# Expert retrieval on one core: query chunks 2 to 7 as plain float32 beside the first expert rows, an earlier hand-back of one weight slot, and a second gate loaded in four steps

### Which function is being tuned?

```python
def peer_ffn(x, w_q, sub_keys, expert_u, expert_v):   # x: rmsnorm of the residual
    ...
        qh = (x_blk @ w_q).reshape(tc, PEER_HEADS, 2, PEER_HALF)        # 8 heads x 2 halves x 128
        scores = jnp.einsum('thpc,hpnc->thpn', qh, skf)                 # 128 keys a half
        s_top, i_top = lax.top_k(scores, PEER_TOPK)                     # 16 a half
        cand = s_top[:, :, 0, :, None] + s_top[:, :, 1, None, :]
        ...
        u = expert_u[e_idx]                                             # 128 experts a token
        v = expert_v[e_idx]
        a = jax.nn.gelu(jnp.einsum('td,thkd->thk', x_blk, u), approximate=False)
        return jnp.einsum('thk,thkd->td', g * a, v)
# second block, layer 0, for the 256 latent and the 256 context tokens:
#   b_gate, c_gate, u = split(h @ conv_w_in); short convolution; @ conv_w_out; feed-forward
```

### What was edited?

Query chunks 0 and 1 stay split; chunk 0 goes alone, and the scores of head 0 follow it, then chunk 1 with the scores of head 1. Chunks 2 to 5 become plain float32 products behind that, and chunks 6 and 7 plain products between the rows, as do the scores of most heads; their two weight chunks get buffers of their own outside the ring. The gathers wait for chunk 1 instead of chunks 5 and 7. The table of context work is moved by about 8 rows. VectorE and ScalarE no longer split query chunks 2 to 7, and the choice of a group comes four rows later from the third group on. The ring slot of the last context chunk is given back at row 242 instead of at the first product of the latent convolution, whose chunks 2 and 3 are split earlier. The four loads of the second gate wait for convolution chunks 3, 5, 7 and 9 instead of all for chunk 1.

```diff
-PEER = []
-for _s in range(8):
-    PEER.append(("peer_q", _s))
-    if _s == 1:
-        PEER += [("turn_x2", _g) for _g in range(2)]
-    if _s >= 3 and _s % 2 == 1:
-        PEER.append(("peer_scores", _s // 2 - 1))
-PEER += [("peer_scores", _g) for _g in range(3, 8)]
+SECOND = 8
+PEER = [("peer_q", 0), ("turn_x2", 0), ("turn_x2", 1), ("peer_scores", 0), ("peer_q", 1), ("peer_scores", SECOND)]
+PEER += [("peer_q", _s) for _s in range(2, 6)] + [("peer_scores", 1), ("peer_scores", 2)]
+PEER += [("peer_q", 6), ("peer_q", 7)] + [("peer_scores", _g) for _g in range(3, 8)]
+RING_Q = 6
+def scores_of(g):
+    return SECOND if g == 1 else g // 2
...
            ("norm2", 0, 1), ("turn_keys", 0, 4), ("mod_turn", 0, 1),
-           ("peer", 0, len(PEER)), ("peer_q", 8, 0)]
+           ("peer", 0, len(PEER)), ("peer_q", RING_Q, 0)]
           + layer0("ctx", [("conv_in_ctx", 12, 12)])
...
-RUNS = [("qkv", 20), ("mix", 4), ("peer_q", 8), ("conv_in_lat", 12), ("up_lat", 33), ("up_1", 33)]
+RUNS = [("qkv", 20), ("mix", 4), ("peer_q", 2), ("conv_in_lat", 12), ("up_lat", 33), ("up_1", 33)]
 LOGGED = ["mixnorm1_ctx", "ffnnorm_lat", "mixnorm1_lat", "ffnnorm1"]
...
-TENSOR_SPANS = [(44, 66), (78, 102), (131, 147)]
+TENSOR_SPANS = [(52, 74), (85, 109), (136, 152)]
...
-CTX_AT = ([("conv_in", _s, 4 * _s) for _s in range(12)] + [("convolve", _g, 44 + 3 * _g) for _g in range(4)]
-          + [("conv_out", _s, 64 + 4 * _s) for _s in range(4)]
-          + [("norm", 0, 92)] + [("up", _s, 100 + 4 * _s) for _s in range(8)]
-          + [("up", _s, 133 + 4 * (_s - 8)) for _s in range(8, 24)]
+CTX_AT = ([("scores", 2, 0), ("query", 6, 2), ("query", 7, 4), ("scores", 3, 4)]
+          + [("scores", _g, 6) for _g in range(4, 8)]
+          + [("conv_in", _s, 8 + 4 * _s) for _s in range(12)] + [("convolve", _g, 52 + 3 * _g) for _g in range(4)]
+          + [("conv_out", _s, 71 + 4 * _s) for _s in range(4)]
+          + [("norm", 0, 99)] + [("up", _s, 107 + 15 * _s // 4) for _s in range(8)]
+          + [("up", _s, 137 + 15 * (_s - 8) // 4) for _s in range(8, 24)]
           + [("down", _s, 200 + 4 * _s) for _s in range(11)])
...
     return 8 * (s // 8) + s // 4 % 2 * (cols // WIDE), cols
+RELEASE_AT = 242
 LATER = 10
-TURN_AT = 131
+TURN_AT = 135
 GAINS_AT = 151
...
                  + [std[:, 0, T + P * j:T + P * j + P] for j in range(2)])
-        ubuf = [view(more, D * j, D) for j in (2, 3, 4, 5, 12, 13)]
+        ubuf = [view(more, D * j, D) for j in (12, 13, 2, 3, 4, 5)]
         vbuf = [view(more, D * j, D) for j in (6, 7, 0, 1, 8, 9, 10, 11)]
...
-        vsum = nlat[:, 0:4, :]
+        vsums = [rows_m[:, :].rearrange("p (k t) -> p k t", k=4), nlat[:, 0:4, :]]
+        query_w = [view(big, 6144, KD, WIDE), sq[:, :, :]]
         onesg = rows_m[:, :].rearrange("p (k n) -> p k n", k=KD)
...
-            load_wide("peer_q", w["peer_w_q"][0], 8)
+            qv = w["peer_w_q"][0].rearrange("(k p) n -> p k n", p=P)
+            def load_query(s):
+                load("peer_q", s, 0, qv[:, :, s * WIDE:(s + 1) * WIDE], (KD, WIDE))
+            for s in range(3):
+                load_query(s)
+            sp.wait_ge(s_mix_lo, 4)
+            sp.dma_start(query_w[0], qv[:, :, 6 * WIDE:7 * WIDE]).then_inc(query_landed[0], 16)
+            wait_full(sp, "norm2", 0)
+            sp.dma_start(query_w[1], qv[:, :, 7 * WIDE:8 * WIDE]).then_inc(query_landed[1], 16)
+            for s in range(3, RING_Q):
+                load_query(s)
             load_context()
...
-            wait_full(pool, "peer_q", 5)
+            wait_full(pool, "peer_q", 1)
             for n in range(UBUFS):
                 fetch_u(n)
-            wait_full(pool, "peer_q", 7)
             for n in range(SLOTS_P):
...
-            wait_full(pool, "conv_in_lat", 1)
             mv = w["mod_w_2"][1].rearrange("(k p) n -> p k n", p=P)
             for part in range(MOD_PARTS):
+                wait_full(pool, "conv_in_lat", 3 + 2 * part)
                 nc.gpsimd.dma_start(bubble_w[part], mv[:, 2 * part:2 * part + 2, 5 * D:6 * D]).then_inc(s_bubble, 16)
...
-            def first_pair(stage, n):
+            def first_pair(stage, n, chunks=(0, 1)):
                 slots = []
-                for c in range(2):
+                for c in chunks:
                     _, _, slot, count = split_of(stage, c)
...
                     pe.wait_ge(s_x_lo, KD * n + k + 1)
-                    for c in range(2):
+                    for c in chunks:
                         b = bank[bank_of(stage, c)]
...
                                 k == m == 0, k == KD - 1, high_of(stage, c), skip_group_check=True)
-                            if m == 0 and (k == c == 0 or c == 1 and k == KD - 1):
+                            released = stage == "conv_in_lat" and c == 0
+                            if m == 0 and not released and (k == c == 0 or c == 1 and k == KD - 1):
                                 opens(stage, c, begun)
...
             def peer_scores(g):
-                t, n = g // 4, g % 4
-                wait_emptied(pe, "peer_q", 2 * n + 1)
+                t, n = (0, 0) if g == SECOND else (g // 4, g % 4)
+                wait_emptied(pe, "peer_q", 2 * n + (0 if g == 0 else 1))
                 wait_emptied(pe, "turn_keys", n)
                 wait_free(pe, "peer_scores", g)
-                for a in range(4):
+                for a in {0: (0, 1), SECOND: (2, 3)}.get(g, range(4)):
                     mm = nc.tensor.matmul(bank[bank_of("peer_scores", g)][:, a * P:(a + 1) * P],
...
-            first_pair("peer_q", 1)
+            def query_chunk(s):
+                if s < RING_Q:
+                    product("peer_q", lat, KD, 0, s)
+                    return
+                pe.wait_ge(query_landed[s - RING_Q], 16)
+                wait_free(pe, "peer_q", s)
+                b = bank[bank_of("peer_q", s)]
+                for m in range(2):
+                    for k in range(KD):
+                        mm = nc.tensor.matmul(b[:, m * T:(m + 1) * T], query_w[s - RING_Q][:, k, m * P:(m + 1) * P],
+                                              lat(k), start=(k == 0), stop=(k == KD - 1))
+                mm.then_inc(full[bank_of("peer_q", s)], 1)
+            first_pair("peer_q", 1, (0,))
             turn_x2()
-            for s in range(2, 8):
-                product_split("peer_q", 0, s)
-                if s >= 3 and s % 2 == 1:
-                    peer_scores(s // 2 - 1)
-            for g in range(3, 8):
-                peer_scores(g)
+            peer_scores(0)
+            product_split("peer_q", 0, 1)
+            peer_scores(SECOND)
+            for s in range(2, 6):
+                query_chunk(s)
+            peer_scores(1)
...
                                               start=(n % P == 0), stop=False)
+                        if n == RELEASE_AT and c == 0:
+                            mm.then_inc(w_free[slot_of("down_ctx", 10)], 1)
                     mm.then_inc(s_vdone, 1)
...
                     for c in range(2):
-                        nc.tensor.matmul(vo[:, 512 * c:512 * c + 512], ident, vsum[:, 2 * c:2 * c + 2, :],
+                        nc.tensor.matmul(vo[:, 512 * c:512 * c + 512], ident, vsums[n // P][:, 2 * c:2 * c + 2, :],
                                          start=False, stop=True).then_inc(s_vsum, 1)
...
                     mod_rows(43)
-                if g < 3:
+                if g < 2:
                     high("peer_q", g)
...
             def scores(g):
-                leave("peer_scores", g, score[:, g // 4, 4 * (g % 4):4 * (g % 4) + 4, :])
-            for s in range(8):
-                if s + 3 < 8:
-                    high("peer_q", s + 3)
+                if g in (0, SECOND):
+                    at = 2 if g == SECOND else 0
+                    leave("peer_scores", g, score[:, 0, at:at + 2, :], cols=slice(P * at, P * at + 2 * P))
+                else:
+                    leave("peer_scores", g, score[:, g // 4, 4 * (g % 4):4 * (g % 4) + 4, :])
+            def leave_query(s):
                 leave("peer_q", s, pq[:, 2 * s:2 * s + 2, :])
-                if s == 1:
-                    leave_x2()
-                if s >= 3 and s % 2 == 1:
-                    scores(s // 2 - 1)
             def peer_exp(g):
...
+            leave_query(0)
+            leave_x2()
+            scores(0)
+            leave_query(1)
+            scores(SECOND)
             peer_exp(0)
-            for g in range(3, 8):
-                scores(g)
-            peer_exp(1)
+            for s in range(2, 4):
+                leave_query(s)
             for quad in range(SLOTS_P // 4):
...
                         .then_inc(s_diag, 1)
-                if quad % 4 == 3 and quad // 4 + 2 < GROUPS_P:
-                    peer_exp(quad // 4 + 2)
+                if quad % 4 == 0 and 2 <= quad // 4 + 1 < GROUPS_P:
+                    peer_exp(quad // 4 + 1)
                 if quad == SQUARE_FIRST // 4:
...
```

(44 more changed lines are left out.)

### What did one profiled run look like?

One profiled execution on the slowest core, in us unless ns is written; L12 is line 12 of the kernel. 1 busy time (PEld: TensorE's weight loads), 2 busy tenths in 40 slices (PEclk: granted clock), 3 DMA queues, 4 the chain that ended last, 5 costly groups with the idle time before them and its releaser, 6 DMA issues.

```text
span 1883.5 us, 24784 instructions
## 1 busy us (share of the span) xinstructions
PE 1722.0 (91%) x9790; PEld 1327.2 (70%) x9790; DVE 1130.0 (60%) x2071; ACT 573.8 (30%) x908; POOL 572.3 (30%) x570
## 2 busy tenths in 40 slices
PE   7999999698879879998868887999999999999999
PEld 6776689666636446666546565989999855579997
DVE  4343355777787886778778667455553225635554
ACT  4343434211121122121211103424333234734332
POOL 0111100376756766557766662000000010000000
PEclk9998999899989989999979899999999999999999
DMA  8997874799999999999999995744555323025653
GB/s 274 322 328 266 290 245 138 260 398 409 409 394 402 409 379 409 409 408 408 408 409 409 409 401 198 270 134 157 187 172 179 101 63 117 1 90 186 193 179 134
DMA packets 223420, 515.93 MB, mean 274 GB/s; under 512 B 13324, under 2 KB 122204, under 8 KB 223324
## 3 DMA queue, kind: packets, MB, share of 16 engines
q0 software_dynamic: 86784, 318.80, 43.6%
q1 hardware_dynamic: 136192, 195.71, 30.3%
q10 hardware_dynamic: 348, 0.11, 0.0%
HBM read 513.53 MB, written 1.05 MB: 273 GB/s over the span
## 4 chain that ended last, share of the span: by engine, by line
PE 58%; DMA 19%; DVE 8%; POOL 7%; issue 5%; ACT 2%; another core or an unknown queue 1%; SPq 0%; DVEq 0%; POOLq 0%
DMA more<-in_peer_v_dram,idx 12%; PE bank L893 9%; PE bank L896 9%; PE bank L894 9%; POOL more L787 7%; PE wide L1288 5%; PE bank L1240 5%; DMA more<-in_peer_u_dram,idx 4%; PE bank L847 2%; PE wide L1041 2%; DVE more L2380 2%; PE wide L1512 1%; DMA weights<-in_w_in_dram 1%; PE bank L1466 1%
## 5 line engine op out<-in xcount | busy, mean ns | idle before, releaser
L1988 DVE TENSOR_TENSOR low_weights<-weights,high_weights 128x2048 fp32r<-128x2048 f32 x108 | 247.4, 2292 | 311.8 <-ACT high_weights L1621 311.3
L2380 DVE CUSTOM_DVE_ANT_0 more<-more,wide 128x1024 f32<-128x1024 f32 x256 | 310.9, 1219 | 143.7 <-DMA more<-in_peer_u_dram,idx 92.1
L893 PE MATMUL bank<-high_input,high_weights 128*128 128x256 f32 x1312 | 375.0, 286 | 13.4 <-DVE low_input L1988 6.7
L894 PE MATMUL bank<-high_input,low_weights 128*128 128x256 f32 x1344 | 378.8, 282 | 0.0
L896 PE MATMUL bank<-low_input,high_weights 128*128 128x256 f32 x1312 | 372.2, 284 | 0.0
L1288 PE MATMUL wide<-more,rstd 128*128 128x512 f32 x476 | 250.9, 661 | 106.0 <-ACT rstd L1802 80.0
L787 POOL DMA_INDIRECT more<-in_peer_u_dram,idx x256 | 275.1, 1075 | 213.8 <-DVE idx L2284 82.7
L1621 ACT ACTIVATE high_weights<-weights 128x2048 fp32r<-128x2048 f32 x108 | 206.6, 1914 | 333.5 <-DMA weights<-in_ffn_w_gate_dram 87.8
L787 POOL DMA_INDIRECT more<-in_peer_v_dram,idx x256 | 251.6, 983 | 137.4 <-issue 70.1
L893 PEld LDWEIGHTS bank<-high_input,high_weights 128*128 128x128 f32 x1312 | 250.0, 191 | 23.1 <-issue 16.9
L894 PEld LDWEIGHTS bank<-high_input,low_weights 128*128 128x128 f32 x1344 | 258.8, 193 | 0.0
(11 more groups left out here) (279 smaller groups left out, 2266.2 us busy)
## 6 DMA issues: line engine op xcount, KB each, us to landing
weights<-in_ffn_w_down_dram SPq DMA_DIRECT2D x33, 1024.0 KB
weights<-in_ffn_w_gate_dram SPq DMA_DIRECT2D x30, 1024.0 KB
weights<-in_ffn_w_up_dram SPq DMA_DIRECT2D x30, 1024.0 KB
weights<-in_conv_w_in_dram SPq DMA_DIRECT2D x24, 1024.0 KB
weights<-in_w_in_dram SPq DMA_DIRECT2D x20, 1024.0 KB
nrm<-in_mod_w_dram POOLq DMA_DIRECT2D x14, 1024.0 KB, 8.3
sq<-in_mod_w_dram POOLq DMA_DIRECT2D x13, 1024.0 KB, 7.2
h_ctx<-in_mod_w_dram POOLq DMA_DIRECT2D x13, 1024.0 KB, 7.1
```

Of the source, the lines that this page charges most:

```text
L893: first = nc.tensor.matmul(out, cut(high), hi, start=start, stop=False, **more_args)
L894: nc.tensor.matmul(out, cut(w_lo[b]), hi, start=False, stop=False, **more_args)
L1988: return nc.vector.tensor_tensor(out, a, b, op)
L2380: nc.vector.tensor_tensor_reduce(u, u, wide[0][:, :], 1.0, 0.0, ALU.mult, ALU.add, dots[:, n % 16:n % 16 + 1]).then_inc(s_dot, 1)
```

### How long did it take before?

| what | value |
|---|---|
| median of 3 runs | 1879.06 us (1874.97 to 1879.71) |
| profiled execution, its time / its span | 1885.23 us / 1883.5 us |
| TensorE busy, granted clock over the span | 1722.0 us (91%), 0.964 |
| VectorE / ScalarE / GpSimd busy | 1130.0 / 573.8 / 572.3 us |
| issue of u gathers, first to last | 345.7 to 1130.5 us |
| issue of v gathers, first to last | 354.7 to 1139.9 us |
| DMA moved by the kernel | 515.93 MB |

### What happened to the run time?

The edit saved 1.2% of the run time.

The changed kernel takes 1856.16 us (median of 4 runs, 1851.1 to 1858.58) against 1879.01 us before. The ratio is 0.9881 with a 95% interval of 0.986 to 0.9903, so 22.9 us are gone. The profiled execution took 1856.31 us with a span of 1854.5 us, 29.0 us under the first trace of before; experiment 6 shows where the other 6 us come from.

A forecast was written before the change was run, and what follows sets the result against it. The prediction took the DMA engines to bound the kernel between the first gathers and the last v row. It summed 1879 - 16 (earlier gathers) - 4 (behind the rows) = 1859 us, 8 times in 10 between 1847 and 1872.

The forecast's parts named there:

- 16 us for the earlier gathers: Row phase: gathers come 23 us earlier; the 24 us ceiling less 6 to 8 us of stalls leaves 16 us.
- 4 us for the convolution weight that no longer waits: Behind the last row: a convolution weight took 16.37 us beside the second gate's 4 MB; removing that wait gives 4 us.
- The row phase is bound by its DMA engines, and ends as much earlier as they get going earlier.: First gathers to last v row: DMA engines busy at 406 GB/s from 380 us on, bytes unchanged.
- Ceiling 24 us, less 6 to 8 us of stalls, leaves 16.: From 320 to 380 us: 9.8 MB missing, 24 us at full rate; stalls leave 16 us of gain.
- The choice of the first group starts near 312 us and ends near 322.: Opening: choice of group 0, begun at 328.81 us before, starts near 312 us and, without three splits, ends near 322.
- The prediction let the turned input come 3 us earlier: Opening: with chunk 0 alone first, the turned input, at 312.52 us before, comes some 3 us earlier.
- Six plain chunks at about 7 us each hold TensorE.: Opening: plain query chunks delay row 0 to near 347 us; the eight v buffers fill at about 350 us.
- The rival that TensorE would become the limit of the row phase: Row phase: v buffers come free late, the 24 us and more are lost, 1885 us; chance of slower 0.05.
- 4 us behind the rows, from the spread loads and the earlier slot.: Latent convolution: TensorE idled 4.0 of 10 us; spread loads and the earlier slot take that away, 4 us.
- all of it is kept behind: Stage behind the latent convolution: it is TensorE's, so the 4 us gained are kept.

The follow-up runs named there:

- experiment 6: The kernel before, unedited, traced a second time: 1878.03 us with a span of 1876.2 us.

### Why was the prediction right?

The main cause of the 22.9 us is that the gathers of the expert rows start some 26 us earlier, ahead of a phase in which the DMA engines run at their limit for most of the time. Moving that one start back, with all else as changed, shows it: with the gathers held behind query chunk 5 the kernel took 1874.61 us, 18.5 us more than the changed kernel's 1856.16 us, and with the gathers held behind chunk 3 it took 1863.29 us, 7.1 us more. The remaining 4 to 5 us come from behind the rows: that part of the change alone, on the kernel before, took 1871.77 us at a ratio of 0.9974 to that kernel.

The time, point by point. The prediction was 1859 us, in a range of 1847 to 1872, from two terms: 16 us for the earlier gathers and 4 us for the convolution weight that no longer waits.

- *The row phase is bound by its DMA engines, and ends as much earlier as they get going earlier.* Right. They run at 406 to 409 GB/s from 380 us on in both kernels, and from 320 to 380 us they went from 243 GB/s (300 and 285 in two more traces with the old opening) to 399. Elsewhere it holds less well, as the end of this section shows. Held back to 355 GB/s by the later start behind chunk 3, the row phase ended 6.3 us later; 2.6 MB at 409 GB/s are 6.5 us.
- *Ceiling 24 us, less 6 to 8 us of stalls, leaves 16.* The sum of this step was near, its two parts were not; that they cancel is luck. The ceiling stood on one trace, in which ScalarE waited 14.0 us, some 9 us of them by chance, and the DMA engines fell to 151 GB/s for 10 us. A second trace of the same kernel moved 395 GB/s there. From 290 to 380 us it moved 21.5 MB (115 GB/s for 30 us and 300 for 60), the changed kernel 29.4 MB (183 and 399): 8.0 MB, or 19.5 us at 409 GB/s, is the better ceiling. And the stalls were sought in the wrong place. At the opening they were small: row 0 was added at 342.57 us, where about 347 was expected, and v buffers came free nearly as fast as the DMA engines filled them, at 399 GB/s. From the norm ahead of the queries to the closing product of the rows, two traces of the kernel before and one with only the part behind the rows took 859.4, 850.4 and 849.7 us, and the changed kernel with the two variants that share its opening 834.4, 832.0 and 837.2: 18.6 us between the means, or 15.5 without the trace that had the chance waits, for 16 predicted.
- *The choice of the first group starts near 312 us and ends near 322.* Right in kind, and 4 us too late: it started at 307.54 us, and the first gather went at 317.8 us. The prediction let the turned input come 3 us earlier; it came at 304.80 us, 5.6 us ahead of the second trace of before (310.36 us), which is about the 5.7 us of the second chunk that no longer goes beside the first. Before, the scores of head 0 lay behind one more weight: ScalarE, whose copy of the scores the choice waits for, first waited for a query weight, which took 5.29 us to land (5.13 and 5.08 us in the two later traces with the old opening), and split it:

```profile
320.57 5.29 DMA weights<-in_peer_w_q_dram
325.89 1.92 ACT high_weights L1621
...
328.29 0.49 ACT more L1589
328.81 0.50 DVE top_scratch L2254 x2
```

- *Six plain chunks at about 7 us each hold TensorE.* Right as a size: four took 27.63 us. They cost little: the DMA engines, which set the pace, stayed full beside them. While TensorE was busy for 59.31 of 60 us, the DMA share was 1.01. The rival that TensorE would become the limit of the row phase, for 1885 us, did not come true here; further on it did for some 60 us (below).
- *4 us behind the rows, from the spread loads and the earlier slot.* The cause was right, its size a little small. With the four gate loads together again the weight took 14.88 us, TensorE idled, and from the closing product to the last convolution copy it was 84.6 us, as in the two traces of before (84.7 and 86.7 us). Five traces with the loads spread took 78.8 to 81.5 us, 5.4 us less on average over all eight. It is the spread: with the early slot alone the wait was back, and with the slot given back late it stayed away (81.5 us). Whether the slot is worth a microsecond is open. That all of it is kept behind is not borne out: from the last convolution copy to the end, the two traces of before took 647.6 and 647.8 us, and the six others 648.4 to 650.7 us. No run shows why.

The two parts by trace, 18.6 and 5.4 us, make 24.0 us, or 20.9 us without the trace with the chance waits, on either side of the 22.9 us by the timed medians. The first pair of traces, 29.0 us apart, says 6 us more than the change is worth, and the chance waits in the old kernel's trace are enough to account for it. What held ScalarE in those waits is not shown: the trace names no releaser, the copies wait for banks that TensorE fills, and no run here took the waits away.

How a weight that is asked for early can land late: in the old kernel a convolution chunk was asked for at 1173.79 us, and the four loads of the gate, 4.2 MB, from the same moment to 1176.0 us on the other queue; further chunks were asked for at 1173.09, 1179.47 and 1185.11 us. In the 16.37 us that the one chunk of 1 MB took, the DMA engines moved 366 GB/s, 6.0 MB in all. The Trainium skill, page "DMA: Bandwidth & Descriptors", section on queues, rings and completion order, says that each DMA engine goes round between the queues it has work for, a packet at a time. That agrees with a load on one queue being slowed by loads on another; the shares that the two queues got were not measured here.

Not all of the earlier start was kept. Against the second trace of before, 19.5 us of bytes were ahead at 380 us, and the closing product came 16.0 us earlier. The place is in the traces: from 740 to 860 us the DMA engines moved 381 to 389 GB/s in all five traces with the new table of context work, and 408 or 409 in all three with the old one, so it is not chance. 21 GB/s less over 120 us are 2.5 MB, or 6.2 us at 409 GB/s; from 620 to 740 us the new table gains 10 GB/s, 2.9 us. The two together are 3.3 of the 3.5 us that are missing. Second trace of before, then the changed kernel, 620 to 740 and 740 to 860 us:

```profile
620.00:740.00 120.00, 103.48 (x326) 64.09 (x327) 94.38 (x218) 27.99 (x61) 82.56 (x85) 0.91 1.01 399
740.00:860.00 120.00, 114.07 (x419) 78.35 (x418) 86.34 (x212) 24.79 (x55) 74.55 (x75) 1.00 1.03 408
```

```profile
620.00:740.00 120.00, 105.39 (x351) 66.86 (x352) 94.20 (x224) 29.62 (x62) 83.45 (x83) 0.97 1.03 409
740.00:860.00 120.00, 110.22 (x404) 76.90 (x403) 82.26 (x198) 22.20 (x50) 70.49 (x71) 0.96 1.00 387
```

There the forecast's own rival came true for a while: TensorE was busy all the time from 770 to 840 us, and the DMA engines were not full (316 GB/s from 790 to 800 us). In the changed kernel TensorE first stands 9.79 us for a tile that VectorE writes late (9.8 to 10.4 us in the five traces, at most 0.3 us with the old table), and from 762 to 839 us the chain of waits is TensorE alone, context products between rows:

```profile
761.67 0.70 DVE big L2039
762.37 0.05 issue
762.42 1.97 PE bank L886 x8
764.38 4.11 PE wide L1325 x8
768.49 6.91 PE bank L1273 x32
...
830.49 6.91 PE bank L1273 x32
837.40 1.73 PE wide L1325 x4
```

The gathers wait 29.5 to 31.3 us in this stretch for v buffers that TensorE's rows free, and 20.1 to 23.8 us with the old table. The first trace of before has TensorE on its chain here too, yet at 409 GB/s; what it lacks is the 10 us stand ahead. No run moved that tile or the table, so this cause is read from the traces and not tested.

### What carries over to other kernels?

Where a long phase runs its DMA engines at their limit, count the bytes that they don't move ahead of it: that number, divided by the full rate, is what an earlier start can give, and work that merely shares the time with the phase, like six slower query products, costs little as long as buffers come back in step. Where they do not, as here for some 60 us in the middle of the phase, the share of the DMA engines shows it. A bulk load that nobody needs soon, issued beside a stream that feeds the engine on the path, should be spread over that stream. Take a second trace of the kernel before ahead of sizing a term from one: here one 60 us stretch of the same kernel read 243 and 300 GB/s in two traces.

### What did the runs show of the hardware?

- A plain float32 product of 128x128 by 256 columns took 0.43 us (27.63 us for 64 of them), which the trace records as two instructions. The three split products of the same size took 0.36 us together (5.7 us for the 16 triples of a chunk, from 306.98 to 312.7 us), so the plain form costs TensorE about 1.2 us a chunk and saves 2.3 us of VectorE and 1.9 us of ScalarE. The Trainium skill, page "FP8 and Floating Point Precision", section "TensorE Precision Notes", says that true float32 is four passes; four times 256 columns, at one column a cycle and 2.4 GHz (the granted clock was 1.00 in this stretch), are 0.43 us. That is an estimate from that page, and the trace agrees.
- In one of three traces with the old opening ScalarE's copies waited 14.0 us without a named releaser, of which 5.06 us are an ordinary wait for TensorE in the second trace. The DMA engines then moved 151 GB/s for 10 us instead of 395. A wait that the trace does not name is not shown to come from outside the core.
- The opening ahead of the queries, whose code is one and the same in the changed kernel and its variants, reached its norm product between 285.08 and 291.91 us in their five traces. A difference of a few microseconds in one pair of traces is read from a mark inside the span, not from zero.
